# Where 160 conditioning chunks are handed out among six stages of a two-block transformer kernel

### What is the reference?

```python
# first block, layers l = 0, 1
shift, scale, gate = jnp.split(sc @ w_ada[l] + b_ada[l], 3, axis=-1)            # latent tokens
shift_c, scale_c, gate_c = jnp.split(sc_ctx @ w_ada[l] + b_ada[l], 3, axis=-1)  # context tokens
h_lat = rms_norm(x, norm_g[l]) * (1.0 + scale[:, None]) + shift[:, None]
p = h @ w_in
...
qm = rms_norm(cq, cq_gain) @ w_uq        # up-projection, rank 512
kvm = rms_norm(ckv, ckv_gain) @ w_ukv
...
x = x + gate[:, None] * merge_groups(o_a, lat_a[3], o_b, lat_b[3], w_out[l])
# second block
mod = sc @ w_ada_2 + b_ada_2
sh1, sc1, ga1, sh2, sc2, ga2 = jnp.split(mod, 6, axis=-1)
```

### What was edited?

Only the plan changes; the number of chunks (160), their order and all instructions stay. Chunks per stage, with the panels after which they come:

| stage | before | after |
|---|---|---|
| first input projection, panels 5 to 34 of 37 | 46 | 48 |
| first up-projection, panels 0 to 5 of 7 | 14 (2, 3, 2, 2, 3, 2) | 9 (1, 1, 1, 2, 2, 2) |
| first out-projection, panels 0 to 13 of 16 | 32 | 35 |
| second input projection, 37 panels | 46 | 48 (a second chunk after panels 26 and 32) |
| second up-projection, panels 0 to 5 of 7 | 9 | 6 (0, 0, 0, 2, 2, 2) |
| second out-projection, panels 0 to 12 of 16 | 13 | 14 |

The two-pass chunks are chunks 0 to 47: before, the last two of them come in the first up-projection; after, all 48 come in the first input projection.

```diff
-        spread(COND, 46, [0] * 5 + [1.1] * 12 + [1.4] * 18 + [0] * 2)
-        spread(COND + 37, 14, [1] * 6 + [0])
-        spread(COND + 44, 32, [1] * 14 + [0] * 2)
-        for j, n in enumerate([2] * 5 + [1] * 12 + [2] * 4 + [1] * 16):
+        spread(COND, 48, [0] * 5 + [1.25] * 12 + [1.4] * 18 + [0] * 2)
+        spread(COND + 37, 9, [1] * 3 + [2] * 3 + [0])
+        spread(COND + 44, 35, [1] * 14 + [0] * 2)
+        for j, n in enumerate([2] * 5 + [1] * 12 + [2] * 4 + ([1] * 5 + [2]) * 2 + [1] * 4):
             ada_after[COND + 60 + j] = n
-        spread(COND + 97, 9, [1] * 6 + [0])
-        spread(COND + 104, N_ADA - 2 * DC - 147, [1] * 13 + [0] * 3)
+        spread(COND + 97, 6, [0] * 3 + [1] * 3 + [0])
+        spread(COND + 104, N_ADA - 2 * DC - 146, [1] * 13 + [0] * 3)
```

### What did one profiled run look like?

How to read it: one execution, slowest core, us unless ns; L and a number is a source line. 1 busy time by engine, 2 the same in 40 slices (tenths; PEclk the granted TensorE clock), 3 DMA queues, 4 the chain that set the end, 5 groups by cost and what they waited for, 6 DMA issues and landing times.

```text
span 3211.1 us, 39670 instructions
## 1 busy us (share of the span) xinstructions
PE 2904.9 (90%) x15110; PEld 2326.2 (72%) x15110; DVE 2462.8 (77%) x3413; ACT 1228.7 (38%) x1881; POOL 696.7 (22%) x732
## 2 busy tenths in 40 slices
PE   7999999899999998999999999999999997756661
PEld 3687886777879897799999999888888885222220
DVE  2488997757878787587644655898989896988887
ACT  3332324443243345445535454444444442111111
POOL 0000000002310000051000000222212225777773
PEclk9999999999999999999999999999999998878886
DMA  9655773526858794377444544999999999999997
GB/s 401 277 199 190 261 281 120 200 115 257 322 215 333 274 366 185 147 294 257 157 146 145 184 171 160 418 411 417 403 415 407 413 396 373 393 409 409 409 411 307
DMA packets 164173, 934.87 MB, mean 291 GB/s; under 512 B 23824, under 2 KB 44560, under 8 KB 56720
## 3 DMA queue, kind: packets, MB, share of 16 engines
q0 software_dynamic: 75264, 503.46, 39.9%
q1 hardware_dynamic: 74896, 405.80, 32.5%
q10 hardware_dynamic: 13824, 23.07, 1.9%
HBM read 902.89 MB, written 29.37 MB: 290 GB/s over the span
## 4 chain that ended last, share of the span: by engine, by line
PE 68%; DVE 15%; DMA 6%; issue 4%; POOL 4%; ACT 2%; DVEq 0%; ACTq 0%; POOLq 0%; SPq 0%
PE psum L1295 33%; PE psum L1194 19%; DVE psum L2675 4%; DMA memh<-dots,memr 3%; PE psum L1492 3%; DVE w_lo L1617 3%; PE psum L1511 2%; POOL memr L1062 2%; POOL memh L1050 2%; DMA memr<-in_panels_dram 2%; PE psum L1245 2%; DVE junk L2151 1%; PE psum L1259 1%; PE psum L1226 1%; PE psum L1433 1%
## 5 line engine op out<-in xcount | busy, mean ns | idle before, releaser
L1617 DVE TENSOR_TENSOR w_lo<-memr,w_hi 128x1024 fp32r<-128x1024 f32 x642 | 776.8, 1232 | 322.2 <-ACT w_hi L1610 321.5
L1610 ACT ACTIVATE w_hi<-memr 128x1024 fp32r<-128x1024 f32 x642 | 672.0, 1057 | 876.8 <-PE psum L1295 338.6
L1295 PE MATMUL psum<-h_hi,w_hi 128*128 128x512 f32 (+1 forms) x1600 | 562.0, 351 | 4.0 <-DVE w_lo L1617 3.4
L1295 PE MATMUL psum<-h_hi,w_lo 128*128 128x512 f32 (+1 forms) x1600 | 548.7, 343 | 0.0
L1295 PE MATMUL psum<-h_lo,w_hi 128*128 128x512 f32 (+1 forms) x1600 | 548.5, 343 | 0.0
L2151 DVE CUSTOM_DVE_ANT_0 junk<-memr 128x2048 bf16<-128x2048 f32 x208 | 486.3, 2338 | 39.0 <-DMA memr<-in_ada_dram 37.0
L1194 PE MATMUL psum<-w_hi,l_hi 128*128 128x512 f32 x1024 | 399.2, 390 | 2.2 <-DVE w_lo L1617 1.3
L1194 PE MATMUL psum<-w_lo,l_hi 128*128 128x512 f32 x1024 | 398.4, 389 | 0.0
L1194 PE MATMUL psum<-w_hi,l_lo 128*128 128x512 f32 x1024 | 398.4, 389 | 0.0
L1538 PE MATMUL psum<-memr,memh 128*128 128x512 f32 x424 | 234.5, 712 | 140.1 <-ACT memh L2070 111.4
L1029 POOL DMA_DIRECT2D memr<-in_ada_dram x160 | 86.1, 538 | 1215.3 <-DVE mod L2154 1091.7
(11 more groups left out here) (334 smaller groups left out, 4667.0 us busy)
## 6 DMA issues: line engine op xcount, KB each, us to landing
memr<-in_panels_dram SPq DMA_DIRECT2D x341, 1024.0 KB, 7.8
memr<-in_ada_dram POOLq DMA_DIRECT2D x160, 1024.0 KB, 5.2
dots<-sq ACTq DMA_DIRECT2D x64, 256.0 KB, 10.1
memh<-in_panels_dram SPq DMA_DIRECT2D x10, 1024.0 KB, 12.6
memr<-in_xin_dram SPq DMA_DIRECT2D x4, 1024.0 KB, 8.4
memr<-in_panels_dram SPq DMA_DIRECT2D x8, 512.0 KB, 15.1
gstore<-sq ACTq DMA_DIRECT2D x16, 256.0 KB, 3.2
memh<-gstore SPq DMA_DIRECT2D x2, 2048.0 KB, 8.0
```

The costliest lines, as they stand in the source:

```text
L1295: ins = pe.matmul(bank(o["bank"])[:, 0:o["w"]], w_[:, c, :], x_[:, kc, :], start=kc == 0 and j == 0, stop=kc == DC - 1 and j == 2)
L1610: act.activation(hi, a, ACT.Copy).then_inc(hi_ready, 1)
L1617: dve.tensor_tensor(lo_, a, hi.bitcast(F32), ALU.subtract).then_inc(lo_ready, 1)
```

### How long did it take before?

| | |
|---|---|
| time, median of 3 runs | 3216.51 us (3216.43 to 3222.12) |
| the profiled execution's own time | 3212.86 us |
| its span | 3211.1 us |
| TensorE busy | 2904.9 us (90%) |
| VectorE busy | 2462.8 us (77%) |
| ScalarE busy | 1228.7 us (38%) |
| GpSimd busy | 696.7 us (22%) |
| chunk passes on VectorE, line 2151 | 208, mean 2338 ns |
| weight loads of chunks, line 1029 | 160 of 1024 KB, median 5.2 us to landing |
| all memory traffic | 934.87 MB, mean 291 GB/s |

### What did the forecast say?

TensorE was taken to bound the projections, except at the beginning of the two up-projections, where VectorE is behind. 11 us gained there less 6 us paid back elsewhere gave 5 us faster: 3211.5 us, range 3203 to 3218.

### Faster or slower?

Run time stayed within half a per cent, up by 0.33%.

The changed kernel took 3230.68 us in the median of 6 runs (3225.95 to 3235.62), the kernel before 3217.67 us beside it (3216.43 to 3222.12, 6 runs). The ratio is 1.0033, with a 95% interval of 1.0023 to 1.0043: slower by about a third of a per cent. The profiled execution took 3225.95 us, its span is 3224.2 us, 13.1 us more than before.

The account below looks back on a forecast made before the run.

Parts of the forecast that it names:

- The gains: Start of both up-projections: fewer chunks before the rotation of the rotary parts, 6.7 and 4.5 us gained, 11 together.
- the 96 matmuls after the first stop: First up-projection: 23.18 us against 21.80 us in the second layer, so the stop also cost about 1.4 us of slower matmuls.
- the price of two more chunks where memory is 95% busy: Second input projection: two more megabytes come while memory is 95% busy, 1 us lost.
- The first out-projection's three chunks: First out-projection: room on VectorE, but the last panel with chunks gets three instead of two and waits for a load: 2 us lost.
- The second out-projection's one chunk: Second out-projection, paced by GpSimd's sums and issues: one more chunk, 2 us lost.
- The first input projection's two chunks: First input projection, earlier part: two more two-pass chunks, 9.4 us, against 16 us free on VectorE: about 1 us lost.
- The forecast's way to the other side: First out-projection's last panel and second input projection each stall for a load, some 5 us: about 3224 us; chance of slower 0.08.
- the part on the rotation: Up-projections, within the slower case: the rotation's wait only turns into a wait for the weight panels.

### Why was the prediction wrong?

The forecast was 3211.5 us, 5 us faster, with 3203 to 3218; measured were 3230.68 us, 0.33% slower.

**The main cause** is the second chunk after two narrow panels (26 and 32) of the second layer's input projection, panels that occupy TensorE for 5.75 us each. Put alone into the kernel before, the two made it 0.39% slower (3231.79 against 3219.37 us); taken out of the changed kernel, they left it level with the kernel before (ratio 1.0001, 0.9989 to 1.0013). Level is still not the 5 us gained that were forecast: by the traces the two out-projections took back 11.7 us, all of the 10.8 us that the up-projections gave.

**The gains were forecast rightly.** The stops of TensorE in the two up-projections, where it waits until VectorE has turned the rotary parts, were to give back 6.7 and 4.5 us; the stages became 5.9 and 4.9 us shorter, and the 96 matmuls after the first stop went from 23.18 to 21.77 us, as forecast.

**The step that failed is the price of two more chunks where memory is 95% busy, put at 1 us.** In the narrow panels it measured 9.2 us, the difference between the changed kernel (85.03 us) and the one without the two (75.79 us), and 11.3 us when the two were put alone into the kernel before (86.03 against 74.78 us). I priced two megabytes as volume; yet the DMA share fell, from 0.95 to 0.91. The price is a place in VectorE's order. Chunks have two buffers, so a load goes out only when the chunk two before is used, and in this stretch a load needs long: in the kernel before the median from issue to landing was 9.0 us for chunks and 9.2 us for panels, against 5.1 us for chunks in the wider panels just before. One chunk after each panel of 5.75 us gives a load nearly two panels' time, and the wait that is left falls behind VectorE's split of the next panel. A second chunk pulls that wait ahead of the split: the load landed just past 1161 us with and without the change, but the split of the next panel began at 1164.17 instead of 1155.88 us, and TensorE stood still for 6.0 us. Behind the stop it ran at a granted clock of 0.50, and its next 48 matmuls took 8.59 us instead of 5.75 us: 2.8 us more, a kind of cost that the forecast counted at the rotation and not here. With the two loads cut to 64 of 2048 columns and all passes kept, the ratio fell from 1.0033 to 1.0009; with the passes cut and the loads kept it stayed at 1.0037. So the length of VectorE's passes isn't the cause, and the loads are the larger part by the end times. What is left with the loads cut (about 0.1%, and 5.2 us of the narrow panels in the one trace) was not taken apart.

The Trainium skill, page "DMA: Bandwidth & Descriptors", section "Anatomy of one DMA", puts a load issued by GpSimd at a fixed 2.0 us and the bytes at 436 GB/s: 4.4 us for a megabyte, an estimate. The 5.0 to 5.3 us in the first out-projection are near that; the 9.0 us of the narrow panels are twice that. The Trainium skill, page "DMA: Bandwidth & Descriptors", section "Queues, rings and completion order", says that each DMA engine takes the queues it has work for in turn. That chunks and panels, from two queues, landed after nearly equal times in the narrow panels (9.0 and 9.2 us) fits this, but no run here shows the turns themselves.

**The first out-projection's three chunks, put at 2 us, cost 6.8 us.** I saw VectorE busy for 86 of 110 us and took the rest for room. But a panel with three chunks is a loop through GpSimd's sum, a load and VectorE of 14.1 us, one with two takes 8.8 us, and with seven of each the mean, 11.45 us, passes TensorE's 10.9 us. With this stage put back to 32 chunks, its trace was back at 175.99 us from 182.92 us. The end time of that kernel was not better (ratio 1.0039, 1.0024 to 1.0054), so it stays open how much of the 6.8 us reaches the end when the second chunks of the narrow panels stand behind it.

**The second out-projection's one chunk, put at 2 us, cost 4.9 us.** It makes one panel's interval between GpSimd's sums 10.8 us (1425.09 to 1435.86) instead of 6.0 us, and TensorE's wait for split weight panels in this stage grew from 2.7 to 7.0 us. Traces with 14 chunks there have 106.66 to 107.31 us, those with 13 have 101.98 and 103.71 us.

**The first input projection's two chunks cost 1.0 us, as forecast.** The forecast's way to the other side, with 3224 us, had the chain stalled for a whole load by the last panel of the first out-projection and by the crowded input projection, while the rotation's wait only changed its form. The stalls for loads were the right kind and too mild, though in the out-projection it was the loop over seven panels and not the last one; the part on the rotation did not come true.

### What carries over to other kernels?

When side work is moved into a stage that looks as if it had room, ask where its waits come to stand in the engine's order. Here a wait in front of the work that feeds the busiest engine stopped that engine for 6.0 us, and the wait for the same load behind that work did not stop it. With two buffers, count the loop from a buffer's release to the next landing, at the landing time of that very stage; here busy share and bytes said little. When a stop is found, look at the clock behind it as well: here it added half as much again. And an average of chunks a panel hides the panels that have one more: reckon those by themselves.

### What did the runs show of the hardware?

A pass that begins while GpSimd adds squares is held up. In the changed kernel's first out-projection, two of GpSimd's additions, the second one without a pass beside it, and the passes on VectorE (start, length):

```profile
832.53 2.61 POOL L1014 TENSOR_TENSOR sq<-sq 128x512 f32<-128x512 f32 x1 [2.98 <-ACT sq L1668]
...
910.07 1.29 POOL L1014 TENSOR_TENSOR sq<-sq 128x512 f32<-128x512 f32 x1 [2.98 <-ACT sq L1668]
```

```profile
831.70 2.28 DVE L2151 CUSTOM_DVE_ANT_0 junk<-memr 128x2048 bf16<-128x2048 f32 x1
...
834.16 3.13 DVE L2151 CUSTOM_DVE_ANT_0 junk<-memr 128x2048 bf16<-128x2048 f32 x1
```

The pass that began before the addition kept its 2.28 us, and the addition took 2.61 us instead of 1.29 us; the pass that began at 834.16, in the middle of the addition (832.53 to 835.14), took 3.13 us, 0.85 us more. Whichever began later was held up. The Trainium skill, page "SBUF — State Buffer", section "Who interferes with whom", says that a VectorE instruction with two inputs from SBUF contends with a GpSimd instruction that reads SBUF, and that the order of issue decides which of the two blocks. These rows agree.

Memory was less busy in the slower kernel (0.91 against 0.95 in the narrow panels): late splits free the panels' buffers late, so the next panels' loads start late. The panel load that the second chunk of panel 26 delayed went out at 1165.41 us, after a wait for the split, where in the kernel before it went out at 1157.12 us; from 1157 to 1166 us the DMA share was 0.65 instead of 1.01, which is full as the view counts it.

TensorE's granted clock fell behind a stop in mid-stage. In the changed kernel the clock was 1.00 up to the stop of 6.0 us, 0.50 in the first 3.56 us of matmuls after it, and 1.00 again from 1172 to 1174 us.
